# Row transposes moved ahead of the down products, and their gather begun one item earlier

**Trace summary.** The page is one execution under the profiler, slowest core; times in us unless marked ns, Lnnn a source line. Parts: engine busy times, 40 slices in busy tenths (PEclk is TensorE's granted clock), DMA queues, the critical chain, the costliest instruction groups (busy, mean ns, idle before and its releaser), DMA issues.

```text
span 1905.4 us, 27758 instructions
## 1 busy us (share of the span) xinstructions
PE 1774.4 (93%) x8287; PEld 1367.8 (72%) x8287; DVE 1440.3 (76%) x2013; ACT 1103.0 (58%) x1529; POOL 236.9 (12%) x289
## 2 busy tenths in 40 slices
PE   4999856888799899999999999999999999999996
PEld 4987725777655577777777777777777777777774
DVE  4556666788623588888888888888888888888885
ACT  4443242333321367777777677677777767777774
POOL 0000001111000111111112112111211211121120
PEclk8999956889899599999999999999999999999998
DMA  7102030000041399999999999999999999999998
GB/s 263 67 1 74 30 114 1 1 1 12 1 171 56 54 312 370 372 355 352 373 371 342 369 371 357 360 370 370 335 373 371 346 351 371 373 336 373 372 348 313
DMA packets 141391, 483.50 MB, mean 254 GB/s; under 512 B 19234, under 2 KB 20468, under 8 KB 141140
## 3 DMA queue, kind: packets, MB, share of 16 engines
q1 hardware_dynamic: 129328, 449.18, 62.3%
q0 software_dynamic: 11888, 33.72, 7.5%
q10 hardware_dynamic: 132, 0.03, 0.0%
HBM read 468.71 MB, written 26.21 MB: 260 GB/s over the span
## 4 chain that ended last, share of the span: by engine, by line
PE 85%; DVE 7%; DMA 3%; ACT 2%; issue 1%; SPq 1%; POOL 0%; DVEq 0%; ACTq 0%; POOLq 0%
PE psum L2057 16%; PE psum L2058 16%; PE psum L2059 16%; PE psum L2045 8%; PE psum L1967 3%; DMA ring<-in_w_down 2%; PE psum L2031 2%; PE psum L2064 2%; PE psum L2038 2%; PE psum L1876 1%; PE psum L1661 1%; PE psum L1663 1%; PE psum L1662 1%; PE psum L1624 1%; PE psum L1625 1%; PE psum L1626 1%
## 5 line engine op out<-in xcount | busy, mean ns | idle before, releaser
L1536 DVE TENSOR_TENSOR w_lo<-ring,w_hi 128x1024 fp32r<-128x1024 f32 x698 | 822.0, 1218 | 175.7 <-ACT w_hi L941 170.7
L941 ACT ACTIVATE w_hi<-ring 128x1024 fp32r<-128x1024 f32 x698 | 713.2, 1055 | 130.9 <-DMA ring<-in_w_down 59.3
L2057 PE MATMUL psum<-w_hi,xe_hi 128*128 128x512 f32 x924 | 390.6, 423 | 0.0
L2059 PE MATMUL psum<-w_hi,xe_lo 128*128 128x512 f32 x924 | 361.3, 391 | 0.0
L2058 PE MATMUL psum<-w_lo,xe_hi 128*128 128x512 f32 x924 | 360.5, 390 | 0.0
L2058 PEld LDWEIGHTS psum<-w_lo,xe_hi 128*128 128x128 f32 x924 | 173.9, 188 | 49.5 <-issue 16.1
L2057 PEld LDWEIGHTS psum<-w_hi,xe_hi 128*128 128x128 f32 x924 | 173.8, 188 | 49.5 <-issue 15.6
L2057 PE MATMUL psum<-w_hi,actT_hi 128*128 128x512 f32 x462 | 201.3, 436 | 0.1
L2059 PEld LDWEIGHTS psum<-w_hi,xe_lo 128*128 128x128 f32 x924 | 173.4, 188 | 37.5
L2058 PE MATMUL psum<-w_lo,actT_hi 128*128 128x512 f32 x462 | 183.5, 397 | 0.0
L2059 PE MATMUL psum<-w_hi,actT_lo 128*128 128x512 f32 x462 | 181.7, 393 | 0.0
(11 more groups left out here) (383 smaller groups left out, 2665.8 us busy)
## 6 DMA issues: line engine op xcount, KB each, us to landing
ring<-in_w_gate_up SPq DMA_DIRECT2D x540, 512.0 KB, 9.4
ring<-in_w_down SPq DMA_DIRECT2D x264, 512.0 KB, 10.1
ring<-in_w_in SPq DMA_DIRECT2D x6, 2048.0 KB, 16.6
ring<-in_w_out SPq DMA_DIRECT2D x2, 2048.0 KB, 15.5
acc<-h POOLq DMA_DIRECT2D x8, 512.0 KB, 5.2
ring<-in_x SPq DMA_DIRECT2D x4, 512.0 KB, 9.1
h<-in_x SPq DMA_DIRECT2D x4, 512.0 KB, 7.0
xs<-r POOLq DMA_DIRECT2D x4, 512.0 KB, 2.9
```

What stands on the lines that cost most here:

```text
L941: A(w_hi[s % RING][:, :], raw_piece(n), ACT.Copy).then_inc(w_hi_ready, 1)
L1536: V.tensor_tensor(w_lo[s % RING][:, :], raw_piece(split_piece_number(s)), f32(w_hi[s % RING][:, :]), ALU.subtract)\
L2057: M(o, hi[:, kk], wh[:, c], start=False, stop=False)
L2059: ins = M(o, lo[:, kk], wh[:, c], start=False, stop=(k == 7))
```

**Timings so far.**

| what | value |
|---|---|
| time, median of 3 runs | 1908.82 us (1905.8 to 1909.78) |
| the profiled execution: its time / its span | 1907.23 us / 1905.4 us |
| busy share: PE, PEld, DVE, ACT, POOL | 93%, 72%, 76%, 58%, 12% |
| chain that ended last, share of the span | PE 85%, DVE 7%, DMA 3%, ACT 2% |
| DMA: moved, mean rate | 483.50 MB, 254 GB/s |
| granted TensorE clock, mean | 0.947 |

**Task.**

```python
def expert_block(args):              # one block of 128 rows and its expert e
    xe, e = args
    gu = xe @ w_gate_up[e] + b_gate_up[e]          # 1024 x 2048
    gate = jnp.minimum(gu[:, 0::2], SWIGLU_LIMIT)
    up = jnp.clip(gu[:, 1::2], -SWIGLU_LIMIT, SWIGLU_LIMIT)
    glu = gate * jax.nn.sigmoid(gate * SWIGLU_ALPHA)
    return (glu * (up + 1.0)) @ w_down[e] + b_down[e]   # 1024 x 1024

xb = x_pad[row_tok].reshape(n_blocks, MOE_BLOCK, D)
y = lax.map(expert_block, (xb, block_e)).reshape(n_rows, D)
y = y * row_gate[:, None]
out = jnp.zeros((n_tok + 1, D)).at[row_tok].add(y)[:n_tok]
```

**Patch.** The transposes of the next item's rows move from behind the product with piece s = 16 to behind s = 13, that is behind the last gate and up product and ahead of the first down product. ScalarE's and VectorE's copies of these rows (copy_xe, low_xe) move ahead of piece 20 and of the second half of actT. GpSimd gathers item 1's rows ahead of the loop, and in pass i those of item i + 2, as soon as the rows of item i + 1 are transposed; the index table has one more column for it, so that one more gather is made in all.

```diff
--- before.py
+++ after.py
@@ -406,7 +406,7 @@
         eidx = ctx.enter_context(nc.sbuf_tensor("eidx", [P, 8 + 1], U32))
         etab_i = ctx.enter_context(nc.sbuf_tensor("etab_i", [P, ITEMS], I32))
         code_i = ctx.enter_context(nc.sbuf_tensor("code_i", [P, 48], I32))
-        idx_tab = ctx.enter_context(nc.sbuf_tensor("idx_tab", [P, ITEMS], U32))
+        idx_tab = ctx.enter_context(nc.sbuf_tensor("idx_tab", [P, ITEMS + 1], U32))
         gather_idx = ctx.enter_context(nc.sbuf_tensor("gather_idx", [P, 1], U32))
         acc_idx = ctx.enter_context(nc.sbuf_tensor("acc_idx", [P, 1], U32))
         nitems_i = ctx.enter_context(nc.sbuf_tensor("nitems_i", [P, 1], I32))
@@ -560,27 +560,30 @@
                 pool.wait_ge(bd_ready, t + 1)
                 pool.dma_start(acc[P * t:P * t + P, :], h_t[t], accum_op=ALU.add).then_inc(acc_done, 16)
             pool.wait_ge(table_ready, 2)
+            pool.wait_ge(x_ps, 1)
+            nc.gpsimd.tensor_copy(gather_idx[:, :], idx_tab[:, 1:2]).then_inc(index_ready, 1)
+            pool.wait_ge(index_ready, 3)
+            gather_rows()
 
             items = pool.value_load(nitems_i[0:1, 0:1], min_val=NE, max_val=ITEMS - 1)
             with pool.Fori(0, items) as i:
                 e_next = pool.value_load(etab_i[0:1, bass.ds(i + 1, 1)], min_val=0, max_val=NE - 1)
-                pool.wait_ge(x_ps, i + 1)
-                gather(i + 1)
-                pool.wait_ge(index_ready, 2 * i + 3)
+                pool.wait_ge(bias_used, i + 1)
+                select_bias(0, e_next)
+                pool.wait_ge(x_ps, i + 2)
+                gather(i + 2)
+                pool.wait_ge(acc_done, 16 * i + 64)
+                nc.gpsimd.tensor_copy(acc_idx[:, :], idx_tab[:, bass.ds(i, 1)]).then_inc(index_ready, 1)
+                pool.wait_ge(index_ready, 2 * i + 5)
                 nc.gpsimd.tensor_copy(gcol, gate_tab[:, bass.ds(i, 1)]).then_inc(gcol_ready, 1)
                 gather_rows()
 
-                pool.wait_ge(acc_done, 16 * i + 64)
-                nc.gpsimd.tensor_copy(acc_idx[:, :], idx_tab[:, bass.ds(i, 1)]).then_inc(index_ready, 1)
-                pool.wait_ge(bias_used, i + 1)
-                select_bias(0, e_next)
-                pool.wait_ge(index_ready, 2 * i + 4)
                 pool.wait_ge(y_ready, i + 2)
                 select_bias(1, e_next)
                 pool.indirect_dma_start(acc, bass.IndirectOffsetOnAxis(ap=acc_idx[:, 0:1], axis=0), y[:, :], None,
                                         compute_op=ALU.add).then_inc(acc_done, 16)
             pool.wait_ge(acc_done, 16 * items + 64)
-            pool.wait_ge(gather_in, 16 * items + 16)
+            pool.wait_ge(gather_in, 16 * items + 32)
 
         @block.scalar
         def _(act_e):
@@ -998,12 +1001,10 @@
                 for n in range(17, 20):
                     round_piece(i, n)
                 sigmoid(i, 1)
+                copy_xe(i + 1)
                 round_piece(i, 20)
                 copy_actT(i, 1)
-                for n in range(2):
-                    round_piece(i + 1, n)
-                copy_xe(i + 1)
-                for n in range(2, AHEAD):
+                for n in range(AHEAD):
                     round_piece(i + 1, n)
                 weigh_y(i)
 
@@ -1527,7 +1528,8 @@
                 tok = ps[6][:, NE:ITEMS]
                 own(V.scalar_tensor_tensor(out=spare[:, NE:], in0=tok, scalar=0.0, in1=bc(konst_at(K_DUMP, P, 1), [P, OVER]),
                                            op0=ALU.is_equal, op1=ALU.mult))
-                own(V.scalar_tensor_tensor(out=idx_tab[:, NE:], in0=tok, scalar=-1.0, in1=spare[:, NE:], op0=ALU.add, op1=ALU.add),
+                own(V.tensor_copy(idx_tab[:, ITEMS:], konst_at(K_DUMP, P, 1)))
+                own(V.scalar_tensor_tensor(out=idx_tab[:, NE:ITEMS], in0=tok, scalar=-1.0, in1=spare[:, NE:], op0=ALU.add, op1=ALU.add),
                     table_ready)
 
             def split_piece(i, s):
@@ -1584,12 +1586,10 @@
                 clamp(i, 1)
                 times_sigmoid(i, 1)
                 split_piece(i, 19)
+                low_xe(i + 1)
                 split_piece(i, 20)
                 low_actT(i, 1)
-                for n in range(2):
-                    split_piece(i + 1, n)
-                low_xe(i + 1)
-                for n in range(2, AHEAD):
+                for n in range(AHEAD):
                     split_piece(i + 1, n)
 
         @block.tensor
@@ -2087,6 +2087,7 @@
                 transpose_act(i, 0)
                 for s in range(11, 14):
                     products(i, s, xe_hi, xe_lo)
+                transpose_rows(i + 1)
                 pe.wait_ge(actT0_ready, i + 1)
                 pe.wait_ge(y_ready, i + 1)
                 plain(i, 16, actT0[:, :])
@@ -2095,7 +2096,6 @@
                     products(i, s, actT_hi, actT_lo)
                 transpose_act(i, 1)
                 products(i, 16, actT_hi, actT_lo)
-                transpose_rows(i + 1)
                 pe.wait_ge(actT_ready, 2 * i + 2)
                 for s in range(17, 21):
                     products(i, s, actT_hi, actT_lo)
```

**Estimate beforehand.** TensorE was taken to bound the expert loop, with VectorE setting a second bound; waits of 0.2 to 0.6 us in each of 33 passes, likeliest 0.35 x 33 = 12 us, gave 1920 us, range 1908 to 1932.

**After the run.** New time over old: 1.0074, so slower.

The changed kernel takes 1923.2 us (1921.77 to 1926.9, 4 runs) against 1908.54 us for the kernel before in the same comparison: ratio 1.0074, 95% interval [1.0058, 1.009], slower by 14.7 us.

What follows compares the result with a forecast made beforehand.

Steps and rivals of the forecast that it cites:

- The floor of the wait: Ahead of product 17: the handoff, about 1.95 us, outlasts the about 1.75 us product 16 covers; at least 0.2 us wait.
- The second bound, xe_lo ahead of actT_lo on VectorE: On VectorE, xe_lo (1.08 us) comes before actT_lo, which ends about 1586.8 against 1586.4 wanted: 0.4 us of wait.
- ScalarE absorbs copy_xe: On ScalarE, 1.94 us of idle before its rounding takes in the moved copy_xe.
- It can only gain what TensorE idles there, under 2 us in all: In the expert loop, no matmul leaves a pass, so gain is limited to TensorE's idle, under 2 us.
- The gather as a side effect that trims the second bound a little: Gather in mid pass: weights may land a little earlier, trimming VectorE's bound towards the first, taking nothing from TensorE's sum.
- The way to the other side, a clamp so early that the handoff fits behind product 16: Earlier weights start VectorE's clamp sooner, TensorE stays packed: 1908 us; chance of a time within 0.2% was 0.23.
- The sum, 0.35 us x 33 = 12 us: Over the loop's 33 passes: 0.2 to 0.6 us lost in each, 7 to 20 us, likeliest 12 us.
- Start and end of the loop move by about 1 us: Outside the loop's passes: its start and end shift by about 1 us.

**Why the prediction was right, and where it was not.**

The forecast was 1920 us, slower by 12; measured were 1923.2 us, slower by 14.7 us (ratio 1.0074 [1.0058, 1.009]).

The main cause is TensorE's own order. The eight row transposes used to stand between product 16 and product 17 and covered the handoff in which ScalarE rounds and VectorE splits the second half of the transposed activation. With them moved ahead of product 14, only product 16 covers it. With the early gather in both kernels and the copies at their old places in both, moving only these transposes took the time from 1904.15 to 1916.25 us, 12.1 us, and the shortest of the passes from 36.78 to 37.14 us. With the row transposes left at their new place and the activation transposes moved one product ahead, which covers the handoff again, the shortest pass was back at 36.78 us. The gather is issued earlier in a pass when the row transposes move (at about 26 us and not 34); it stays at 26 us in that last kernel, so it is not what made the shortest passes longer.

- **The floor of the wait**: forecast was at least 0.2 us per pass, from a handoff of about 1.95 us against 1.75 us of product 16 and transposes. Right in its path, and too small. Measured in the shortest passes: 1.96 us from the start of the activation transposes to the end of actT_lo, and 0.13 us more until product 17 starts, against 1.84 us of transposes and product 16: a wait of 0.25 us. The second matmul of product 17 then starts 0.34 us behind the first instead of 0.233. Together that is about the 0.34 us by which the shortest passes are longer, and both are gone in the kernel with the activation transposes earlier (0.23 and 0.24 us).
- **The second bound, xe_lo ahead of actT_lo on VectorE**: forecast 0.4 us of wait. Right in kind: putting ScalarE's and VectorE's copies back alone took the changed kernel to 1916.25 us, 7.0 us less across two comparisons, 5.3 us of it in the loop of the traces. It acts only in passes in which VectorE starts its clamp late, so it adds 0.17 us to the mean pass and nothing to the shortest; in the worst pass the wait is 1.07 us. (In the pass of the kernel before that it reads, the forecast has product 17 wanted at 1586.4 and the row transposes begin at 1585.61 and step for 0.87 us, which would be 1586.48; the trace has 1586.40. Nothing rests on it.)
- **"ScalarE absorbs copy_xe"**: right. After the change it is still idle for 2.17 us ahead of its rounding in one of the shortest passes.
- **"It can only gain what TensorE idles there, under 2 us in all"**: wrong. The early gather alone made the kernel 5.1 us faster (ratio 0.9975 [0.9963, 0.9987]), 2.7 us of it in the loop of the two traces; where the rest lies is open. The windows with TensorE busy for 99.99 of 100 us and 100.00 of 100 us hid waits: the kernel before had passes of 36.80 to 37.85 us for the same work, and its mean of 36.98 us over the 36.81 us of an undisturbed pass is 5.6 us in 32 passes. They lie in the same handoff, ahead of product 17 (1.03 us from product 16's last matmul to its first in the shortest passes, up to 1.28 in long ones), and in the longest ahead of the activation transposes. A matmul is counted as busy for 0.39 us while the next starts 0.23 us behind it, so a wait shorter than 0.16 us leaves no gap. By the Trainium skill, page "Perfetto Trace Analysis", section "Identifying the Most-Contended Engine", the busy share of matmuls is no good measure of how near TensorE is to its limit. The trace agrees: 93% before and after, with 14.6 us between the spans.
- **The gather as a side effect that trims the second bound a little**: too small. Without its gather part the change takes 1936.8 us, 13.6 us more, with 30 of 32 passes over 37.3 us. Against the float32 product of piece 16, the median start of VectorE's clamp is 0.65 us earlier with the gather part in the change (0.17 us ahead instead of 0.49 behind), and 0.60 us earlier where nothing else was changed (0.78 us behind instead of 1.38). Whether earlier weights do this was not tested by itself; the gather's median time from issue to landing fell from 9.4 to 7.1 us, which fits a gather that no longer shares the DMA engines with the accumulation. The gather part also moves GpSimd's selection of the bias, and that was not parted from it; TensorE waits for neither in the stretch from y to that float32 product, which takes 23.68 to 23.71 us in every pass of the kernels before and with the early gather alone.
- **The way to the other side, a clamp so early that the handoff fits behind product 16**: the clamp did come early, and the handoff did not fit. Where actT_lo begins 0.03 us behind the rounding, the wait of 0.25 us is still there.
- **The sum, 0.35 us x 33 = 12 us**: 0.38 us x 32 passes = 12.0 us between the two traces. That it fits so well is in part luck, as two terms were off in opposite directions. In the loops of the traces the moved row transposes cost 9.4 us and the moved copies 5.3, and the gather gave 2.7 back; in the medians these are 12.1, 7.0 and 5.1 us, which add up to 14.0 by the way they were taken and so are no second proof of it. The three do not simply add, as the gather is worth 5.1 us by itself and 13.6 us in the change.
- **"Start and end of the loop move by about 1 us"**: in the profiled executions the first y came 3.0 us later, 2.6 us of it from ahead of the loop, and the stretch behind the last y was 0.4 us shorter. In the stretch of 510 to 530 us, in code that is the same, the granted clock was 0.50 and 0.91 where it had been 0.71 and 1.00. The kernel with the early gather alone shows the same there (0.50 and 0.88) and has the lowest median of all, so this is not put down to the change; how much of it is in the median is open. Of the 14.6 us between the two spans 12.0 are in the loop and 2.6 outside it, where the forecast had about 1.

**What to carry to other kernels.**

When a block of work is moved on the engine that is the bottleneck, look at what it stood between: filler ahead of a product that waits for a round trip over two other engines is worth the wait that it covers. Count that round trip from the first instruction that feeds it until the waiting product can start (here 1.96 us and 0.13 us) and compare it with the bottleneck's work between them, before and after. And judge headroom by the spread of the pass lengths, not by idle that the profile prints. Test a change of several parts by its parts: here one part alone is a gain of 5.1 us, and the others cost nearly four times that (12.1 and 7.0 us).

**What the runs showed of the hardware.**

- A wait of TensorE of 0.25 us showed as no idle on the matmul's row, as the one before was counted as busy for 0.40 us of the 0.48. It shows in start-to-start distances (0.48 instead of 0.233 us) and in the weight loads ([0.52 <-issue]).
- The float32r matmuls of 512 columns start 0.233 us apart in the down products of the shortest passes, at a granted clock of 1.00 (window 1888 to 1897 us of the kernel after); in the gate and up products of the same loop the median is 0.227 us. By the Trainium skill, page "TensorE: Matmul & The Clock Gate", section "Wait — 56ns, not 53.3ns?", back-to-back matmuls of 512 columns start 215.7 ns apart at the full clock. Here the measurement decides, and is 8% and 5% above that; what the difference is was not tested.
- A gather issued 3.1 us behind an accumulation landed in 9.4 us, and the accumulation in 10.7 (medians). Issued in mid pass, over 10 us from the nearest accumulation, the gather takes 7.1 us and the accumulation still 10.8. Issued 4.9 us ahead of the accumulation, as with the early gather alone, it takes 7.0 us. These are the gather's issues and landings and the accumulation's median before, then after:

```profile
L541 POOL DMA_INDIRECT xg<-xs,gather_idx x34: 1085/1886/1892, 639.7 to 1856.9; - x34
...
DMA to landing us min/median/max: 3.4/9.4/10.8
...
acc<-y,acc_idx POOLq DMA_INDIRECT x33, 10.7
```

```profile
L541 POOL DMA_INDIRECT xg<-xs,gather_idx x35: 1049/1085/1560, 642.3 to 1891.6; - x35
...
DMA to landing us min/median/max: 3.3/7.1/9.2
...
acc<-y,acc_idx POOLq DMA_INDIRECT x33, 10.8
```
